# A macaron block on eight cores: the column sums of three kinds of norms placed later in TensorE's order

## The edit

Three kinds of sums stand later in TensorE's list, and the scales and scalings that depend on them later in ScalarE's and VectorE's: those of G3A1, G3B1 and GFA1 behind the second gate and up of a feed-forward pass (they were behind the first); that of G1B1 two steps of the side work later, that is one product of 22 matmuls, with its scalings in pairs instead of all at once; those of G3A0 and G3B0 one product of w_out later.

```diff
 # TensorE
-            def up(p, side, after_first=None):
+            def up(p, side, after_second=None):
...
-                        if after_first is not None:
-                            after_first()
-                            after_first = None
+                        if after_second is not None and j == 1:
+                            after_second()
+                            after_second = None
...
 # w_out of TensorE
-                    if n == 8:
+                    if n == 9:
                         sum_rest(NORM_OUT[w][0])
...
             up(2, sum_far("G1B0", 20 + 8), lambda: sum_rest("G3A1"))
-            down(2, sum_far("G1B1", 16))
+            down(2, sum_far("G1B1", 18))
             up(3, nothing(), lambda: sum_rest("GFA1"))
...
 # ScalarE (up as on TensorE, with scale(after_second))
-            def scale_far(nid, ticks):
+            def scale_far(nid, ticks, more=1):
...
-                yield
+                for _ in range(more):
+                    yield
                 scale(nid)
...
-                    if n == 8:
+                    if n == 9:
                         scale(NORM_OUT[w][0])
...
-            down(2, scale_far("G1B1", 9))
+            down(2, scale_far("G1B1", 9, 3))
...
 # VectorE (up as on TensorE)
-                    if n == 10:
+                    if n == 11:
                         rest = apply_pairs(NORM_OUT[w][0], *into_hs(0))
...
             def ahead():
                 yield from add_far("G1B1", 9)
-                yield
-                apply_all("G1B1", xp_ap, lambda kc: hs_ap(kc, 1))
-                yield
+                for _ in range(4):
+                    yield
+                yield from apply_pairs("G1B1", xp_ap, lambda kc: hs_ap(kc, 1))
```

More of the change, by code:

```diff
@@ L954, in up @@
                                      func=AF.Silu).then_inc(s_act, AC.did("silu", p, j, s))
-                        if after_first is not None:
-                            scale(after_first)
-                            after_first = None
+                        if after_second is not None and j == 1:
+                            scale(after_second)
+                            after_second = None
                         step(side)
```

## The computation

```python
x = x + 0.5 * swiglu(rmsnorm(x, ffn1_norm), ...)        # pass 0, 1, 3 of the kernel
h = rmsnorm(x, mix_norm)
...                                                     # w_in, pooling, attention, gates
x = x + merged @ w_out
x = x + 0.5 * swiglu(rmsnorm(x, ffn2_norm), ...)        # pass 2, 4
return rmsnorm(x, final_norm)

def rmsnorm(x, g):
    return x * lax.rsqrt(jnp.mean(x * x, axis=-1, keepdims=True) + EPS) * g

def swiglu(x, w_gate, w_up, w_down):
    return (jax.nn.silu(x @ w_gate) * (x @ w_up)) @ w_down
```

## Baseline

| | us |
|---|---|
| median of 3 runs | 1510.83 |
| lowest run | 1509.44 |
| profiled execution, its own time | 1509.86 |
| its span on the slowest core | 1508.3 |
| its spans over the 8 cores | 1504.4 to 1508.3 |

### Profiler output for the unedited kernel

How to read it: one execution, slowest core, us unless ns; L and a number is a source line. 1 busy time by engine, 2 the same in 40 slices (tenths; PEclk the granted TensorE clock), 3 DMA queues, 4 the chain that set the end, 5 groups by cost and what they waited for, 6 DMA issues and landing times.

```text
span 1508.3 us, 20127 instructions; the slowest of 8 cores (1504.4 to 1508.3 us)
## 1 busy us (share of the span) xinstructions
PE 1477.1 (98%) x7574; PEld 669.1 (44%) x7574; DVE 550.4 (36%) x880; ACT 461.3 (31%) x696; POOL 99.6 (7%) x157
## 2 busy tenths in 40 slices
PE   5999999999999999999999999999999999999997
PEld 2444444444444444444444444444444444444445
DVE  2323325112536565222335322224626556122124
ACT  3313112211357635123122311112358534111112
POOL 0000000001000004000000000000000004000000
PEclk9999999999999999999999999999999999999999
DMA  9853345998640443633353983344430642442323
GB/s 196 190 102 60 58 86 97 191 176 146 106 85 2 75 94 93 111 76 67 58 129 72 188 221 58 56 77 83 83 63 2 105 91 47 95 80 47 61 52 112
DMA packets 32478, 142.85 MB, mean 95 GB/s; under 512 B 2816, under 2 KB 5248, under 8 KB 21888
## 3 DMA queue, kind: packets, MB, share of 16 engines
q0 software_dynamic: 18000, 115.09, 43.4%
q1 hardware_dynamic: 14384, 26.48, 5.5%
HBM read 248.25 MB, written 8.39 MB: 170 GB/s over the span
## 4 chain that ended last, share of the span: by engine, by line
PE 93%; DMA 3%; DVE 2%; ACT 1%; issue 1%; POOL 0%; DVEq 0%; SPq 0%; ACTq 0%; POOLq 0%
PE ps L585 44%; PE ps L601 22%; PE ps L515 10%; PE ps L703 7%; PE ps L766 4%; PE ps L749 3%; DMA xs<-xT 2%; PE ps L725 2%; DMA ring<-wst 1%; PE ps L519 1%; DVE hs L1159 1%; PE ps L648 1%; PE ps L664 0%; PE ps L789 0%; DVE xs L1426 0%
## 5 line engine op out<-in xcount | busy, mean ns | idle before, releaser
L585 PE MATMUL ps<-hs,ring 128*128 128x512 bf16 x3168 | 689.3, 380 | 4.5 <-DMA ring<-wst 4.1
L585 PEld LDWEIGHTS ps<-hs,ring 128*128 128x128 bf16 x3168 | 309.9, 98 | 381.4 <-issue 10.4
L601 PE MATMUL ps<-areg,ring 128*128 128x512 bf16 x1518 | 331.9, 380 | 0.0
L1225 DVE TENSOR_TENSOR areg<-ftmp,ps 128x512 bf16<-128x512 f32 x198 | 135.6, 687 | 520.6 <-PE ps L585 487.9
L953 ACT ACTIVATE ftmp<-ps 128x512 f32<-128x512 f32 x198 | 118.2, 597 | 505.2 <-PE ps L585 505.1
L601 PEld LDWEIGHTS ps<-areg,ring 128*128 128x128 bf16 x1518 | 148.9, 98 | 179.1 <-issue 1.9
L457 POOL DMA_DIRECT2D ring<-wst x123 | 65.0, 529 | 1310.0 <-PE ps L585 616.3
L895 ACT ACTIVATE sqt<-xs 128x512 bf16<-128x512 f32 x105 | 65.2, 629 | 277.6 <-DVE xs L1239 233.7
L515 PE MATMUL ps<-areg,ring 128*128 128x512 bf16 (+1 forms) x544 | 117.0, 367 | 0.0
L1239 DVE SCALAR_TENSOR_TENSOR xs<-ps,xs 128x512 f32<-128x512 f32 x69 | 47.6, 690 | 155.7 <-PE ps L601 155.7
L703 PE MATMUL ps<-hs,ring 128*128 128x512 bf16 x384 | 83.9, 379 | 0.0
(11 more groups left out here) (91 smaller groups left out, 733.4 us busy)
## 6 DMA issues: line engine op xcount, KB each, us to landing
ring<-wst POOLq DMA_DIRECT2D x81, 1024.0 KB, 9.8
ring<-wst POOLq DMA_DIRECT2D x40, 704.0 KB, 6.7
xs<-xT SPq DMA_DIRECT2D x3, 2048.0 KB, 24.1
outT<-xs SPq DMA_DIRECT2D x12, 512.0 KB, 22.6
areg<-xT SPq DMA_DIRECT2D x3, 1536.0 KB, 9.0
xs<-xT SPq DMA_DIRECT2D x8, 512.0 KB, 13.4
outT<-xs SPq DMA_DIRECT2D x8, 256.0 KB, 2.6
ring<-wst POOLq DMA_DIRECT2D x2, 512.0 KB, 8.9
```

The source lines that it names most:

```text
L585: ins = t.matmul(bank_ap(b), ring[:, k % RING_SLOTS, base + kc * 128:base + (kc + 1) * 128], hs[:, kc, cols], start=(kc == 0), stop=(kc == 7))
L601: ins = t.matmul(bank_ap(b), ring[:, sl, j * 128:(j + 1) * 128], a_ap(j, s), start=(j == 0), stop=(j == NJ - 1))
L1225: e.tensor_tensor(out=a_ap(j, s), in0=ftmp[:, TMP.of("silu", p, j, s), :], in1=bank_ap(BANK.of("up", p, j, s)), op=ALU.mult).then_inc(s_dv ...
```

## On the chip

The kernel needs nearly the same time, 0.14% more.

The changed kernel takes 1512.69 us (median of 21 runs) against 1510.19 us (21 runs): ratio 1.0014, 95% interval 1.0007 to 1.0020. It is 2.1 us slower, small but outside the noise. The profiled execution took 1511.52 us, with 1509.9 us on its slowest core (core 7) and 1505.6 to 1509.9 us over the cores.

What follows compares the result with a forecast made beforehand. The prediction took TensorE, busy 98%, as the bound; minus 3.9 us for two vanished waits and plus 1.6 or a little less for w_out gave about minus 2.6 us: 1508.2 us, range 1504.5 to 1511.5.

Steps and rivals of the forecast that it cites:

- That TensorE bounds the kernel and only its idle time can move: Whole kernel: TensorE is busy 98% of the span, no matmul is added or removed, so only idle time changes.
- the two waits vanish: Ones-matmuls: G1B1's wait in pass 2 (2.0 us) and G3A1's and G3B1's (1.9 us together) both go, minus 3.9 us.
- The sum: Whole kernel: minus 3.9 us for the waits, plus 1.6 or a little less for w_out, about minus 2.6 us.
- what was said for them, 1.9 us: After a pass's first gate and up: the wait for G3A1's and G3B1's sums, 1.9 us together, should vanish.
- w_out's last pair of scalings comes about 0.8 us later, for plus 1.6 us over two passes,: In w_out: the last scalings of hs end about 0.8 us later, TensorE waits that out twice, plus 1.6 us.
- already the edge: Start of the next pass, before the change: 16 matmuls on hs took 3.90 us instead of 3.5.
- The strongest way to slower: Scalings in w_out slip 2.4 us in both windows and the second half's bind too: 5.4 us given back, 1512.3 us.
- Its second leg: Slower case, second half of a pass: the scalings of that half bind TensorE too.
- the 0.3 us allowed for the second half's scalings: G3A1's eight scalings end near 608.6, just when TensorE takes that half's last chunk: plus 0.3 us at most.

## Afterwards

### Why the prediction was wrong

The prediction said 1508.2 us, 2 to 3 us less; the kernel became 2.1 us slower (ratio 1.0014). The main cause is the part in w_out: there the norm's scalings on VectorE begin one product later, the last of them ends 2.3 us later, and TensorE, at the start of passes 2 and 4, stops three times for 2.1 us in each and on some cores runs the next matmuls at half its clock. With that part put back as it was, and the two other parts kept, the kernel took 1504.99 us. With everything as changed, but the eight scalings run at once instead of in pairs between VectorE's evictions (its additions of finished products to x), it took 1504.97 us.

- **That TensorE bounds the kernel and only its idle time can move** was right: 98% busy before and after, with the same 7574 matmuls. But "idle time" left something out. Some of the cost of a wait stands in the busy time of the matmuls behind it, at a granted clock of 0.5 to 0.7. Where it comes it is about 1.7 us a place, beside stops of 2.0 to 2.1 us.
- **That the two waits vanish**, G1B1's and that of the sums of G3A1 and G3B1, was right: no row of either is left. The sum put them at 3.9 us. For G1B1 2.0 us was too little on the slowest core, where the eleven matmuls behind it took 4.18 us instead of 2.54: with this part alone the kernel gained 3.6 us (2.3 to 5.0). The sums of G3A1 and G3B1 behind the second gate and up gave what was said for them, 1.9 us, only with w_out put back: there both passes lose 0.3 us instead of 1.4, and 1504.99 us is 2.0 us under the 1506.98 us of G1B1's part alone. GFA1 had no wait before and its move brought nothing that the traces show; it was not run by itself, nor were the sums of G3A1 and G3B1.
- **That w_out's last pair of scalings comes about 0.8 us later, for plus 1.6 us over two passes,** is the step that failed. It came 2.3 us later, and at the start of each of the passes 2 and 4 TensorE loses 2.6 us with this part (4.3 where the clock drops) and 0.3 us with it put back: at least plus 4.6 us instead of 1.6. The first pair waits for an eviction, that eviction waits for its product, and the product is the next in TensorE's order; so the whole 1.73 us of a product went through: the first pair began 7.76 us ahead of the pass before, and 6.03 us after. VectorE did not win it back, since a turn of one eviction and one pair takes longer than the product beside it: 1.9 us or more in the trace. The rest is the first and last pair, 0.2 and 0.4 us slower. The prediction had named the edge, "already the edge", and then let only half of the slip reach it.
- **The strongest way to slower**, scalings later by a whole turn of 2.4 us and 1512.3 us, is nearly what happened at w_out. That its time is near the measured 1512.69 us is luck: it was met through other terms, the lower clock on one side and the larger gain at G1B1 on the other. Its second leg did not happen: with w_out put back, the eight late scalings of the second half cost 0.2 us.
- **The sum** was a little off in itself: minus 3.9 and plus 1.6 are minus 2.3 us, and with the 0.3 us allowed for the second half's scalings minus 2.0, where the prediction took minus 2.6. Nor do its terms simply add: with the part in w_out alone each of the two passes loses 2.6 us too, since during the stops GpSimd finishes the low part that the ones-matmuls would have waited for. So in the changed kernel the move of G3A1's and G3B1's sums gained nothing. What the traces bear out: by the certain terms alone the change is even, minus 2.2 us at G1B1 and twice plus 1.2 us (2.6 instead of 1.4) at the passes. The clock decides the rest. In the two profiled executions the drop came on 2 of 8 cores at one place before, and at 10 of 16 places (two passes on eight cores) after; the slowest core had one drop before and two after, 1.7 us more. Of the other executions only each core's mean clock is on record.

What stays open is when the drop comes. Cores with the same stops, to 0.01 us, differ in it, and no run here separates the drop from the stop. So how much of the 2.1 us is the clock is read from one execution of each kernel, not shown by an experiment.

### What to carry to other kernels

Before a reduction is laid later in an engine's order to spare that engine a wait, follow what it feeds to its next reader: here a sum without any wait was moved together with two that had one, and its reader had no slack. The slack to compare is that of the last of the dependent pieces; here the pieces took turns with other work on their engine and inherited the whole delay. Where such a sum has to stay late, a cure that worked here is to run the urgent pieces ahead of work that nobody waits for (1504.97 us). But the later sum itself brought nothing: without its move the kernel took 1504.99 us.

A wait on TensorE is to be priced with the matmuls behind it. Compare their mean with that of a quiet stretch, core by core, since the slowest core sets the time.

### What the runs showed of the hardware

A single idle stretch of 2.02 us, or three of 0.28, 1.19 and 0.64 us close together, was followed on some cores by a stretch at a granted clock of 0.50 to 0.70, the lower of the two levels (1.2 GHz) for part of it, which cost 1.7 us; on other cores of the same execution it was not. One of 0.95 us, before the ones-matmuls of passes 2 and 4 in the kernel before, was followed by none on any core. The Trainium skill ("TensorE: Matmul & The Clock Gate", Part 1: The HAM clock gate) has the two levels; the traces agree: the lowest granted clock in a stretch of 2 us was 0.50, between stretches near 1.00. Within one execution of the changed kernel, 25 matmuls behind the same stops took 7.24 us on one core and 5.56 us on another.

Two scalings of VectorE took 3.25 us while GpSimd added (585.60 to 588.31) and 1.40 us while it was idle for all but the last 0.3 us (589.39 to 590.79; GpSimd began again at 590.45). The Trainium skill ("GPSIMD Engine Reference", 1. Specifications) says that GpSimd shares its SBUF interfaces with VectorE and that instructions with two SBUF inputs contend, which the scalings have; the trace agrees. No run takes GpSimd's adds away, so the cause is not shown by experiment. It matters for the slack here, since the first pair met these adds on every core in both kernels: 3.0 us before, when it began 0.24 us behind them, and 3.25 us after.
